# Unread matmuls on TensorE at the start and at routing, a split last output block, and five expert loads moved ahead

**Trace summary.** The page is one execution under the profiler, slowest core; times in us unless marked ns, Lnnn a source line. Parts: engine busy times, 40 slices in busy tenths (PEclk is TensorE's granted clock), DMA queues, the critical chain, the costliest instruction groups (busy, mean ns, idle before and its releaser), DMA issues.

```text
span 1643.6 us, 20425 instructions
## 1 busy us (share of the span) xinstructions
PE 1526.8 (93%) x8346; PEld 860.5 (52%) x8346; DVE 674.5 (41%) x806; ACT 381.6 (23%) x457; POOL 205.7 (13%) x129
## 2 busy tenths in 40 slices
PE   6999999889999999989999999988988988988987
PEld 5977777677777988863433432423323323223221
DVE  6779788889996565320111111201201110110111
ACT  6445555664234544301000000000000000000000
POOL 0567730004662000000000000000000000000000
PEclk9999999999999999989999999999999999999999
DMA  8684447336566565799999999999999999999998
GB/s 296 208 202 129 129 141 193 107 121 193 162 187 193 192 230 188 283 388 409 426 427 426 427 427 428 427 427 428 428 427 427 427 427 427 427 427 427 427 427 336
DMA packets 156631, 527.31 MB, mean 321 GB/s; under 512 B 42624, under 2 KB 53504, under 8 KB 107920
## 3 DMA queue, kind: packets, MB, share of 16 engines
q1 hardware_dynamic: 156560, 526.33, 83.0%
HBM read 521.05 MB, written 5.18 MB: 320 GB/s over the span
## 4 chain that ended last, share of the span: by engine, by line
PE 61%; DMA 21%; DVE 13%; ACT 3%; issue 1%; SPq 1%; DVEq 0%; ACTq 0%
DMA buf<-in_w 20%; PE acc L909 17%; PE acc L903 9%; PE acc L577 8%; PE acc L579 7%; PE acc L578 7%; DVE wlo L1250 4%; PE mis L833 4%; PE acc L861 3%; ACT whi L990 1%; PE mis L674 1%; SPq L510 1%; DVE Z L349 1%; DVE ztmp L347 1%; DVE Z L346 1%
## 5 line engine op out<-in xcount | busy, mean ns | idle before, releaser
L909 PE MATMUL acc<-buf,gT 128*64 128x512 f32 x2048 | 473.9, 600 | 34.9 <-DMA buf<-in_w 34.3
L909 PEld LDWEIGHTS acc<-buf,gT 128*64 128x64 f32 x2048 | 133.9, 136 | 357.8 <-issue 245.3
L1250 DVE TENSOR_TENSOR wlo<-raw,whi 128x2048 fp32r<-128x2048 f32 x100 | 245.9, 2459 | 127.3 <-ACT whi L990 125.6
L990 ACT ACTIVATE whi<-raw 128x2048 fp32r<-128x2048 f32 x100 | 191.8, 1918 | 309.5 <-PE acc L579 300.9
L903 PE MATMUL acc<-buf,hT 128*64 128x512 f32 x928 | 211.0, 597 | 21.3 <-DMA buf<-in_w 12.4
L577 PE MATMUL acc<-whi,xh 128*128 128x512 f32 x448 | 180.0, 402 | 0.0
L579 PE MATMUL acc<-whi,xl 128*128 128x512 f32 x448 | 176.1, 393 | 0.0
L578 PE MATMUL acc<-wlo,xh 128*128 128x512 f32 x448 | 176.0, 393 | 0.0
L1613 DVE TENSOR_TENSOR hid<-sgm,acc 128x512 f32<-128x512 f32 x16 | 11.0, 688 | 325.3 <-PE acc L909 325.3
L903 PEld LDWEIGHTS acc<-buf,hT 128*64 128x64 f32 x928 | 66.0, 136 | 146.5 <-issue 107.7
L1590 DVE TENSOR_TENSOR xo<-acc,xo 128x1024 f32<-128x1024 f32 x60 | 73.5, 1225 | 141.2 <-PE acc L861 141.2
(11 more groups left out here) (286 smaller groups left out, 1691.7 us busy)
## 6 DMA issues: line engine op xcount, KB each, us to landing
buf<-in_w SPq DMA_DIRECT2D x380, 1024.0 KB, 26.0
raw<-in_w_in SPq DMA_DIRECT2D x64, 1024.0 KB, 5.4
raw<-in_w_out SPq DMA_DIRECT2D x16, 1024.0 KB, 5.0
raw<-in_w_attn_up SPq DMA_DIRECT2D x8, 1024.0 KB, 5.6
raw<-in_w_ssm_up SPq DMA_DIRECT2D x8, 1024.0 KB, 5.1
Tm<-lag_scratch SPq DMA_DIRECT2D x64, 64.0 KB, 4.5
raw<-in_w_glu SPq DMA_DIRECT2D x4, 1024.0 KB, 5.0
extra<-in_w SPq DMA_DIRECT2D x4, 1024.0 KB, 13.8
```

The source lines that it names most:

```text
L909: ins = mm(acc[64 * h:64 * h + 64, int(w == "w3")], gT[:, 2 * k + i, SLOTS * e2:SLOTS * e2 + SLOTS], b[:, 1024 * i + 512 * h:1024 * i + 51 ...
L990: a(whi[:, n % SPL], raw[:, n % RAW], ACT.Copy).then_inc(hi_ready, 1)
L1250: tt_(wlo[:, n % SPL], raw[:, n % RAW], whi[:, n % SPL].bitcast(F32), ALU.subtract).then_inc(lo_ready, 1)
```

**Timings so far.**

| what | value |
|---|---|
| time, median of 3 runs | 1646.28 us (1646.01 to 1646.71) |
| time of the profiled execution | 1645.36 us, its span 1643.6 us |
| TensorE (PE) busy | 1526.8 us, 93% of the span |
| VectorE (DVE) busy | 674.5 us, 41% |
| ScalarE (ACT) busy | 381.6 us, 23% |
| DMA traffic | 527.31 MB, mean 321 GB/s |
| chain that ended last | PE 61%, DMA 21%, DVE 13%, ACT 3% |
| first unit's first product starts | 19.93 us |
| last w_out product (L579) starts | 709.71 us |
| first expert product (L909) starts | 729.34 us |

**Reference program.**

```python
xn = rmsnorm(x, norm1)
x = x + hybrid_mixer(xn, ...)      # h = xn @ w_in; attention and S5 branches; merged @ w_out
xn2 = rmsnorm(x, norm2)
# hier_moe:
g_logits = tf @ w_rg + b_rg        # 4 groups, top 1
e_logits = tf @ w_re + b_re        # 16 experts, top 2 within the group
for e in range(16):
    hid = silu(t @ w1[e]) * (t @ w3[e])
    out = out + combine[:, e:e+1] * (hid @ w2[e])
x = x + out
```

**Modification.** On TensorE, `keep_busy` issues 128x128 products of `ident` with itself into a PSUM bank that nobody reads: 17 ahead of the first turn, 9 ahead of unit 0, and 4, 3 and 14 around the last turn and the last logits. The last output block is added, squared and turned in two halves of 128 tokens, and its turned copy is shared by ScalarE and VectorE. Five of the experts' units are loaded from the 92nd mixer unit on, one after each raw load, instead of after the 100th.

```diff
@@ -104,6 +104,8 @@
 NBUF = 16
 
 EXTRA = range(16, 20)
+
+EARLY = 92
 
 TAIL = [(j, half) for half in range(2) for j in range(4)]
 
@@ -298,6 +300,7 @@
         glu_s, s_hi, s_ready = sem("glu_s"), sem("s_hi"), sem("s_ready")
         merged, m_turned, m_hi, m_ready = sem("merged"), sem("m_turned"), sem("m_hi"), sem("m_ready")
         x_back, xnew = sem("x_back"), sem("xnew_ready")
+        xn_last, xnT_rest = sem("xn_last"), sem("xnT_rest")
         landed2 = [sem(f"expert_unit_landed{i}") for i in range(NBUF)]
         extra_landed = [sem(f"extra_unit_landed{i}") for i in range(len(EXTRA))]
         r_load, ssq_out, xn_turned = sem("router_in"), sem("ssq_out"), sem("xn_turned")
@@ -413,6 +416,17 @@
 
         @block.sync
         def _(sp):
+            def source(q, U, tail=False):
...
+
             for tt in range(TT):
                 sp.dma_start(x0[:, tt], io["x"][tt * P:(tt + 1) * P]).then_inc(x_in[tt], 16)
             sp.dma_start(ident[:], io["ident"]).then_inc(c_load, 16)
@@ -490,21 +504,14 @@
                     sp.dma_start(rcs[:], io["router_rows"]).then_inc(r_load, 16)
                     sp.dma_start(n2f[:], io["norm2_features"]).then_inc(r_load, 16)
                     sp.dma_start(n2g[:], io["norm2_pairs"]).then_inc(r_load, 16)
+                if 0 <= n - EARLY < 5:
+                    if n == EARLY:
+                        sp.wait_ge(m_ready, 4)
+                    sp.dma_start(buf[n - EARLY][:], source(0, n - EARLY)).then_inc(landed2[n - EARLY], 16)
                 if n == last("GLU", 1) + 7:
                     sp.wait_ge(s_ready, 2)
                     for tt in range(TT):
                         sp.dma_start(xn[:, tt], io["x"][tt * P:(tt + 1) * P]).then_inc(x_back, 16)
-
-            def source(q, U, tail=False):
...
 
             def load(q, U):
                 sp.dma_start(buf[ring(U) % NBUF][:], source(q, U)).then_inc(landed2[ring(U) % NBUF], 16)
@@ -515,10 +522,8 @@
                         sp.wait_ge(unit_used, q * PU + (NU + p * NP * PU + U - NBUF + 1))
                         load(q, U)
                 if p == 0:
-                    for U in range(PU):
-                        if U == 0:
-                            sp.wait_ge(m_ready, 4)
-                        elif 5 <= U < 8:
+                    for U in range(5, PU):
+                        if U < 8:
                             sp.wait_ge(lo_ready, NU - 3 + U - 4)
                         elif 8 <= U < 14:
                             sp.wait_ge(unit_used, NU - 3 + (U - 8) // 2 + 1)
@@ -579,11 +584,14 @@
                 return mm(out, a_lo, b_hi, start=False, stop=stop, skip_group_check=True)
 
             def turn_new_x(f):
-                evacuated(pe, B_OUT + f)
+                if f < 3:
+                    evacuated(pe, B_OUT + f)
                 if f:
                     pe.wait_ge(xnT_ready, f)
-                for k in range(4):
-                    for tt in range(TT):
+                for tt in range(TT):
+                    if f == 3:
+                        pe.wait_ge(xn_last, tt + 1)
+                    for k in range(4):
                         ins = nc.tensor.transpose(view(mis, k * S + tt * P, [[1, P]]),
                                                   xn[:, tt, (4 * f + k) * P:(4 * f + k + 1) * P], ident[:])
                 ins.then_inc(xn_turned, 1)
@@ -593,12 +601,19 @@
                 if f == 0:
                     pe.wait_ge(wr_scaled, 1)
                 for k in range(4 * f, 4 * f + 4):
+                    if k == KT - 2:
+                        pe.wait_ge(xnT_rest, 1)
                     for tt in range(TT):
                         ins = mm(view(mis, 1024 + 32 * tt, [[1, NL]]), xnT[:, k, tt * P:(tt + 1) * P], wr[:, k],
                                  start=k == 0 and tt == 0, stop=k == KT - 1, skip_group_check=True)
                 if f == 3:
                     ins.then_inc(logits, 1)
 
+
+            def keep_busy(times, bank):
+
+                for _ in range(times):
+                    mm(acc[:, bank, 0:P], ident[:], ident[:], start=True, stop=True, skip_group_check=True)
 
             def turn_x(q):
                 pe.wait_ge([xs_act, xs_dve][q // 2], TT * (q % 2 + 1))
@@ -612,8 +627,10 @@
                 ins.then_inc(x_turned, 1)
 
             pe.wait_ge(c_load, 32)
+            keep_busy(17, 3)
             turn_x(0)
             turn_x(1)
+            keep_busy(9, 3)
 
             halves = {"GLU": (gh, gl), "AT": (oh, ol), "SS": (sh, sl), "OUT": (mh, ml)}
             for n, (b, ku) in enumerate(UNITS):
@@ -803,8 +820,13 @@
                             ins = nc.tensor.transpose(view(mis, h * S + tt * P, [[1, P]]), orow[:, tt, h], ident[:])
                     ins.then_inc(o_turned, 1)
 
+            spare = 2 * ((B_OUT + 2) % 2)
+            evacuated(pe, B_OUT + 2)
+            keep_busy(4, spare)
             turn_new_x(3)
+            keep_busy(3, spare)
             router_logits(3)
+            keep_busy(14, spare)
 
             pe.wait_ge(mask_ready, 1)
             for tt in range(TT):
@@ -1150,15 +1172,19 @@
                 for f in range(4):
                     if n == LAST[B_OUT + f] + LAG:
 
-                        evacuated(act, B_OUT + f)
+                        if f < 3:
+                            evacuated(act, B_OUT + f)
                         if f >= 2:
                             act.wait_ge(ssq_out, 2 * (f - 1))
                         for tt in range(TT):
+                            if f == 3:
+                                act.wait_ge(xn_last, tt + 1)
                             a(xsq[:, tt, f % 2], xn[:, tt, 512 * f:512 * f + 512], ACT.Square,
                               accum_out=ssq[:, 4 * tt + f:4 * tt + f + 1]).then_inc(ssq_out, 1)
                     if n == LAST[B_OUT + f] + LAG + (1 if f < 3 else 0):
                         act.wait_ge(xn_turned, f + 1)
-                        a(xnT[:, 4 * f:4 * f + 4], view(mis, 0, [[1, 4 * S]]), ACT.Copy).then_inc(xnT_ready, 1)
+                        nk = 4 if f < 3 else 2
+                        a(xnT[:, 4 * f:4 * f + nk], view(mis, 0, [[1, nk * S]]), ACT.Copy).then_inc(xnT_ready, 1)
                     if n == last("SS", f) + 2 + LAG:
                         act.wait_ge(m_turned, f + 1)
                         a(mh[:, 4 * f:4 * f + 4], view(mis, 1024 * (f % 2), [[1, 1024]]), ACT.Copy).then_inc(m_hi, 1)
@@ -1356,10 +1382,17 @@
                     if kind == "OUT":
                         if f == 0:
                             dve.wait_ge(x_back, 32)
-                        xv = xn[:, :, 512 * f:512 * f + 512]
-                        tt_(xv, view(acc, 1024 * (b % 2), [[512, 2], [1, 512]]), xv, ALU.add
-                            ).then_inc(acc_free[b % 2], 1)
-                        own(acc_free[b % 2], b // 2 + 1)
+                        if f < 3:
+                            xv = xn[:, :, 512 * f:512 * f + 512]
+                            tt_(xv, view(acc, 1024 * (b % 2), [[512, 2], [1, 512]]), xv, ALU.add
+                                ).then_inc(acc_free[b % 2], 1)
+                            own(acc_free[b % 2], b // 2 + 1)
+                        else:
+                            for tt in range(TT):
+                                xv = xn[:, tt, 512 * f:512 * f + 512]
+                                tt_(xv, acc[:, 2 * (b % 2) + tt], xv, ALU.add).then_inc(xn_last, 1)
+                            dve.wait_ge(xn_turned, 4)
+                            v.tensor_copy(xnT[:, 14:16], view(mis, 2 * S, [[S, 2], [1, S]])).then_inc(xnT_rest, 1)
                 if n == LAST[B_OUT] + LAG:
                     dve.wait_ge(r_load, 112)
                     tt_(wr[:], wr[:], view(n2f, 0, [[1, KT], [0, NL]]), ALU.mult).then_inc(wr_scaled, 1)
```

More of the change, by code:

```diff
@@ L415, in _ @@
         def _(sp):
+            def source(q, U, tail=False):
+                w, k = EUNITS[U % NEU]
+                e = 2 * q + U // NEU
+                if tail:
+                    j, half = TAIL[U % NEU - 16]
+                    return io[w][bass.ds(e, 1), :, 1024 * half:1024 * half + 1024].rearrange(
+                        "o (a j p) c -> j p (o a) c", a=2, j=4)[j]
+                if w == "w2":
+                    return io[w][bass.ds(e, 1), k * P:(k + 1) * P, :].rearrange("o p c -> p (o c)")
+                return io[w][bass.ds(e, 1), k * 2 * P:(k + 1) * 2 * P, :].rearrange("o (p i) c -> p (o i c)", p=P)
             for tt in range(TT):
```

**Predicted.** Where the change acts, slow TensorE chains bound the kernel; the experts are DMA-bound, but their start is gated. Start 2.9 us and routing 3.9 sum to 6.8 us: 1640 us, range 1637.8 to 1643.8.

**Effect.** Run time stayed within half a per cent, down by 0.31%.

The changed kernel takes 1640.69 us (median of 8 runs, 1638.64 to 1643.47), where the kernel before took 1646.38 us beside it (8 runs, 1645.36 to 1646.96). The ratio is 0.9969, with a 95% interval of 0.9960 to 0.9978: 5.7 us less by the medians. The changed kernel scatters over 4.8 us in its 8 runs, the kernel before over 1.6 in these 8; but 28 other runs of the kernel before spread over 5.0 us (1643.80 to 1648.82), so a wider scatter of the changed kernel is not shown.

A forecast was written before the change was run, and what follows sets the result against it.

The forecast's parts named there:

- The start: First turn and unit 0: turn at full clock saves about 1.1 us, unit 0 about 1.8, together 2.9 us.
- Routing: From the last output block to the experts: logits 2.0 us, ranks 0.5 and gathers 1.4 saved, together 3.9 us.
- The logits: At routing: operand 0.6 us earlier, logits take half as long, VectorE starts on them 2.0 us sooner.
- The ranks: At routing, between the logits and the gathers: to save 0.5 us.
- The gathers: At routing, the 32 gathers ahead of the experts: to save 1.4 us.
- The early loads: Five expert units loaded early: nothing by themselves, but they let the end follow TensorE's earlier start.
- all twenty buffers fill some 12 us sooner: Expert weight buffers, full before only at 731 us: the five early units fill them some 12 us sooner.
- The feared delay of w_out's weights: Output units: expert loads delay weights, TensorE waits 2.45 us for each of five, 12 us, about 1652 us; chance slower 0.04.

**Why the prediction was right, and which steps were not.**

The prediction was 1640 us, 1637.8 to 1643.8, and the kernel takes 1640.69 us against 1646.38. The total was right; two of its steps were not, and one source was not seen. In the profiled executions the terms added up to 6.9 us where 6.8 were forecast, but that closeness is luck: 1.6 us came from a stage that the prediction did not name, and routing gave 1.1 us less than it said. The medians differ by 5.7 us.

**Main cause.** The experts are bound by the weights' traffic, but when that stage begins is set by TensorE: in eight profiled kernels the end came 914.2 to 915.8 us behind the first expert product, which moved between 720.9 and 729.3 us. In the changed kernel it moved from 729.3 to 722.4 us, 6.9 us, and the span shrank by the same 6.9 us, from 1643.6 to 1636.7. The 6.9 us are 2.5 at the start, 1.6 in the attention stage and 2.8 at routing. The one kernel that fits less well had only the routing part of the change: its experts started 1.6 us earlier and its profiled end came 0.5 earlier. What took the other 1.1 us is open; by the medians that kernel gained 1.9 us.

**The start, forecast at 2.9 us from turns and a first unit at full clock: right.** The turn behind unit 0 starts 2.46 us earlier (27.57 to 25.11 us). The missing 0.4 us is a cost of the change itself: the 17 unread products ran until 15.02 us and held up the first turn, which before began at 14.64. With the start products alone the kernel took 1643.39 us against 1646.66, and the last output block came 2.4 us earlier, so the mixer passes the gain on. Unit 0 ran at 0.12 us a step from its start on in all five profiled kernels with these products, while each of the three without them had 3.2 to 4.2 us at 0.21. The Trainium skill, in Part 1 of the page "TensorE: Matmul & The Clock Gate", describes a gate with the two levels of 1.2 and 2.4 GHz that follows how busy the engine has been. By that rule busy products ahead of the work raise the clock for it, and these traces agree.

**Routing, forecast at 3.9 us: right in kind, too large.** It gave 2.8 us: the 19.1 us from the last block's addition to the first expert product became 16.3. The 3.9 us were 2.0 for the logits, 0.5 for the ranks and 1.4 for the gathers.

- The logits were to be taken 2.0 us sooner, 0.6 by the split and the rest by the clock, up to the limit set by VectorE's reciprocal root for the norm. They came 2.3 us sooner, and the limit was that one: the root's last operation starts at 710.93 us and the logits are taken at 711.13, without a wait, where VectorE had waited 2.24 us before.
- But the prediction credited the clock held by the products with much of this, and that step is not borne out. With all 21 products at routing removed, and the split block kept, VectorE takes the logits the same 5.0 us behind the addition; in the three profiled kernels with the old block it took them 6.6 to 7.3 us behind it. So the split gave 1.6 to 2.3 us. It brought the logits forward, and in the execution without products they ran ahead of the drop of the clock.
- The ranks were to save 0.5 us and saved 0.36: 5.96 us instead of 6.32 from the logits to the gathers. This difference stands between the four profiled kernels with products at routing and the four without, and it is all that the changed kernel's products are shown to have given. Without them the experts started 16.8 us behind the last block, with the same 21 products 16.3, 16.4 and 17.7 us in three kernels, and the ratio to the kernel before was 0.9969 without them and with them.
- The gathers were to save 1.4 us. They saved 0.18: 5.36 us against 5.54. After the last unread product TensorE idled for 0.7 us ahead of the ranks and for 1.1 us behind them, and the clock fell to its low level just there (0.58 in the window from 716 to 720 us). With three more products ahead of the ranks and four behind them the clock stayed at 1.00 and the 32 gathers took 4.04 us. So the mechanism was right and its condition was missed: the products must last until the work that is to profit. This rests on one profiled execution; the median of that kernel, 1640.11 us, does not stand out from the changed kernel's.

**The early loads, forecast as giving nothing by themselves but letting the end follow: the first half right, the second wrong.** Alone they gave a ratio of 1.0004 (0.9995 to 1.0013). Taken out of the changed kernel they cost nothing that the runs resolve: 1640.59 us, where with them it takes 1640.69. The failed step was that all twenty buffers fill some 12 us sooner. The last of them landed by 729.5 us with the early loads and by 731.2 us without, 1.7 us sooner in an execution that was 1.4 us ahead anyway. The queue was already at 1.01 of its capacity from 680 to 700 us without them; with them it fell to 0.60 there, since the buffers of the following units were still held by the mixer. What was brought forward was given back as an idle queue. Without them the queue is still busy, at 428 GB/s, from 732 to 736 us, so the earlier start of TensorE finds its data either way. The feared delay of w_out's weights did not come either: their median to landing stayed 5.0 us.

**Not foreseen: the attention stage.** Before, the clock dropped four times between 290 and 405 us, where TensorE waits up to about 2 us at a time for VectorE. In the changed kernel's profiled execution it dropped once, at 320 us, and the drop that is missing at 290 us made the stage 1.6 us shorter: behind a wait of 2.1 us on VectorE, score products of 1.14 us instead of 2.08 gave 0.9 us, and the products right behind them the rest. The stretch from the start of these score products to the next products of `wT` took 6.7 us in the two profiled kernels without a drop there, 8.2 to 8.3 us in the five with a drop of 3.4 us, and 9.6 us in the one with a drop of 6.8 us.

Whether such drops make the scatter of the runs is not shown. In the changed kernel the mean granted clock goes with the time (0.997 in the quickest of eight runs, 0.994 in the two slowest), and so it does in the four others with the start's products. In 28 runs of the kernel before it does not (the quickest had 0.991, the slowest 0.990), nor in the two kernels that had only the early loads or only the routing part. If the median run of the changed kernel, 2.05 us above the profiled one, has lost the 1.6 us again, then what the change gives reliably is the start and the routing, about 5.3 us by the profiles; but the kernel before's median is also 1.0 us above its profiled run, so the spans do not settle this.

**What to carry to other kernels.**

Unread matmuls pay where they last until the work that shall run at the high clock. At the start 26 of them brought the last output block 2.4 us forward. At routing 21 that stopped about 3 us ahead of the gathers gave 0.36 us and left the gathers at 5.36 us; seven more, which filled the gap, brought them to 4.04 in the one execution profiled. Products that last too long hold up the real work, here by 0.4 us.

Ask of an earlier load which buffer the next one needs. Here the queue was full in the stretch that seemed to gain, and the loads only moved its idle time.

Compare more than one pair of traces before a stretch of slow clock is put down to a change. The same 32 gathers took 5.54, 6.29 and 6.18 us in three kernels whose routing is the same.

Look for what starts a bandwidth-bound stage. It may be an engine with much slack later, and most of what is won ahead of it is won for the whole.

**What the runs showed of the hardware that was not expected.**

In this kernel TensorE's clock falls to 1.2 GHz in places where the engine is idle only for about 2 us at a time (2.47 us of matmuls from 290 to 295 us, longest wait 2.15 us, clock 0.87). Four kernels whose TensorE work is the same up to the last output block had one, one, two and three such drops in the attention stage. The page "TensorE: Matmul & The Clock Gate" of the Trainium skill says in Part 1 that the gate's monitor runs free of the kernel, so that the moment of a change varies from run to run. These runs agree: the kernel with only the start products had mean clocks from 0.991 to 0.995 over its eleven runs.

At the start the record shows a granted clock of 1.00 from 0 us on, while the steps of unit 0 took 0.21 us until 24.1 us and 0.12 after, in the kernel before. There the durations are to be trusted, not the clock column. In the kernel with the early loads alone, which starts the same way, unit 0 began at 0.12 us a step, fell to 0.21 from 21.5 to 24.7 us and returned to 0.12, and there the column did show it (0.66 from 20 to 25 us).
